# Issuing the broadcast of the relative-position bias table earlier, from another SBUF buffer

## The diff under test

The DMA that broadcasts brow into bias_d is issued right after ScalarE has copied inv_rms out of PSUM, before it makes the indexer's key (high_key); before, it was issued in the midst of the indexer, after the relus of step 12. brow lies elsewhere: in R3 + 35 KB, where the values v of the last two blocks of tokens are written later. So ScalarE waits for the end of the DMA before it writes the first of those two (b == NT - 2).

```diff
-    brow = at("brow", [A_HEADS, 3 * P], F32, RX + 8 * KB)
+    brow = at("brow", [A_HEADS, 3 * P], F32, R3 + 35 * KB)
...
             act.activation(inv_rms[:, hf * HALF:(hf + 1) * HALF], ps[:, 6 + hf, :], ACT.Copy).then_inc(inv_ready, 1)
+        act.wait_ge(bias_row, 1)
+        act.dma_start(bias_d, brow[:, :].unsqueeze(1).to_broadcast([A_HEADS, P, 3 * P])).then_inc(bias_out, 16)
         high_key(0)
         high_key(1)
...
             if name == "score":
                 relus(a, b)
             else:
+                if b == NT - 2:
+                    act.wait_ge(bias_out, 16)
                 values_out(name, a, b)
             if i in (7, 11):
                 high(C_AV + 2 + (i == 11))
-            if i == 12:
-                act.wait_ge(bias_row, 1)
-                act.dma_start(bias_d, brow[:, :].unsqueeze(1).to_broadcast([A_HEADS, P, 3 * P])).then_inc(bias_out, 16)
```

## The computation

```python
il = jnp.einsum('bthd,bsd->bths', qib, k_idx).astype(jnp.float32) * IDX_DIM ** -0.5
score = jnp.einsum('bth,bths->bts', wb.astype(jnp.float32), jax.nn.relu(il))
score = jnp.where(causal[None], score, -jnp.inf)
_, idx = lax.top_k(score, topk)
...
bias = rel_table[t5_bucket(q_pos[None, :, None] - idx)].astype(jnp.float32)
logits = jnp.einsum('bthd,btkhd->bthk', qb, k_sel).astype(jnp.float32) * dh ** -0.5
logits = logits + jnp.moveaxis(bias, -1, -2)
```

## Baseline

| | |
|---|---|
| median of 3 runs | 1008.28 us |
| lowest and highest | 1003.76 and 1008.56 us |
| the profiled execution | 1008.28 us, span 1006.2 us |
| TensorE (PE) busy | 963.6 us, 96% of the span |
| VectorE (DVE) busy | 640.3 us, 64% |
| ScalarE (ACT) busy | 530.7 us, 53% |
| GpSimd (POOL) busy | 343.6 us, 34% |
| DMA queue q1 (loads and stores of SyncE) | 68496 packets, 81.33 MB, 25.1% of 16 engines' span |
| DMA queue q10 (those of ScalarE) | 1416 packets, 1.63 MB, 1.4% |

### One profiled run, no edit

The page is one execution under the profiler, slowest core; times in us unless marked ns, Lnnn a source line. Parts: engine busy times, 40 slices in busy tenths (PEclk is TensorE's granted clock), DMA queues, the critical chain, the costliest instruction groups (busy, mean ns, idle before and its releaser), DMA issues.

```text
span 1006.2 us, 15059 instructions
## 1 busy us (share of the span) xinstructions
PE 963.6 (96%) x5650; PEld 784.5 (78%) x5650; DVE 640.3 (64%) x1100; ACT 530.7 (53%) x909; POOL 343.6 (34%) x437
## 2 busy tenths in 40 slices
PE   7999999999998999899998979999999999999997
PEld 5888898888776777676766758888888888888885
DVE  5348899399798935446363634674649393989252
ACT  6647687867664344545454743333355372775211
POOL 0012364366776535432321651110422231225200
PEclk9999998999999999999999889999999999999999
DMA  9415321001332332330111543222212111113062
GB/s 352 152 43 76 61 55 42 2 21 53 95 95 63 96 125 66 126 95 22 33 47 45 205 144 126 85 83 83 84 45 61 42 46 59 42 36 123 10 209 83
DMA packets 69982, 83.88 MB, mean 83 GB/s; under 512 B 3432, under 2 KB 52632, under 8 KB 69912
## 3 DMA queue, kind: packets, MB, share of 16 engines
q1 hardware_dynamic: 68496, 81.33, 25.1%
q10 hardware_dynamic: 1416, 1.63, 1.4%
HBM read 64.07 MB, written 18.35 MB: 82 GB/s over the span
## 4 chain that ended last, share of the span: by engine, by line
PE 57%; DVE 5%; ACT 2%; issue 2%; DMA 1%; POOL 1%; DVEq 0%; POOLq 0%; ACTq 0%
PE ps L1746 16%; PE ps L1747 16%; PE ps L1748 15%; PE ps L2017 3%; PE ps L2001 3%; PE ps L1858 1%; ACT pT L1107 1%; DMA g_two<-gla_d 1%; PE ps L1859 1%; PE ps L1860 1%; DMA gla_d<-g_two 1%; POOL g_two L775 1%; PE ps L2080 1%; DVE tmp L1615 1%; DVE xt L1620 0%
## 5 line engine op out<-in xcount | busy, mean ns | idle before, releaser
L1746 PE MATMUL ps<-hH,wH 128*128 128x512 f32 (+1 forms) x356 | 141.1, 396 | 0.9 <-DVE scaled L1496 0.9
L1748 PE MATMUL ps<-hH,wL 128*128 128x512 f32 (+1 forms) x356 | 135.7, 381 | 0.0
L1747 PE MATMUL ps<-hL,wH 128*128 128x512 f32 (+1 forms) x356 | 135.6, 381 | 0.0
L1746 PE MATMUL ps<-h1H,w_slot_H 128*128 128x512 f32 x256 | 99.8, 390 | 0.0
L1748 PE MATMUL ps<-h1H,w_slot_L 128*128 128x512 f32 x256 | 99.6, 389 | 0.0
L1747 PE MATMUL ps<-h1L,w_slot_H 128*128 128x512 f32 x256 | 99.6, 389 | 0.0
L1359 DVE TENSOR_SCALAR_CACHE_REDUCE junk<-score,cand 128x768 bf16<-128x768 f32 (+3 forms) x128 | 96.6, 810 | 1.1
L671 POOL TENSOR_TENSOR wL<-raw,wH 128x1024 fp32r<-128x1024 f32 x28 | 70.2, 2512 | 56.8 <-ACT wH L863 56.4
L668 POOL TENSOR_TENSOR w_slot_L<-raw,w_slot_H 128x1024 fp32r<-128x1024 f32 x16 | 41.4, 2587 | 125.0 <-ACT w_slot_H L859 125.0
L1746 PEld LDWEIGHTS ps<-hH,wH 128*128 128x128 f32 x356 | 67.0, 188 | 16.8 <-issue 5.2
L1746 PE MATMUL ps<-wH,hH 128*128 128x256 f32 x256 | 76.7, 300 | 3.0 <-ACT bv L947 2.4
(11 more groups left out here) (287 smaller groups left out, 2363.6 us busy)
## 6 DMA issues: line engine op xcount, KB each, us to landing
raw<-in_even_w_in SPq DMA_DIRECT2D x28, 512.0 KB, 4.1
raw<-in_odd_w_in SPq DMA_DIRECT2D x16, 512.0 KB, 4.0
xt<-in_x_cols SPq DMA_DIRECT2D x8, 512.0 KB, 8.5
xn<-in_x SPq DMA_DIRECT2D x8, 512.0 KB, 9.9
gate_d<-gst SPq DMA_DIRECT2D x16, 256.0 KB, 2.1
raw_row<-in_even_w_out SPq DMA_DIRECT2D x8, 512.0 KB, 3.3
xt<-in_x SPq DMA_DIRECT2D x8, 512.0 KB, 3.5
x_d<-xt SPq DMA_DIRECT2D x8, 512.0 KB, 2.6
```

The costliest lines, as they stand in the source:

```text
L1746: pe.matmul(dst, lH, rH, start=k == 0, stop=False)
L1747: pe.matmul(dst, lH, rL, start=False, stop=False)
L1748: return pe.matmul(dst, lL, rH, start=False, stop=k == nk - 1)
```

## Expected

The prediction took TensorE to set the pace where the change acts; no work added or removed, no gain from earlier landing, and about 1 us lost to a late weight load summed to about +1 us: 1009 us, range 1004 to 1013.

## On the chip

The edit cost 0.87% of the run time.

The changed kernel took 1012.92 us (median of 7 runs, 1011.7 to 1020.07), the kernel before 1007.57 us (median of 7, 1002.43 to 1008.75). The ratio is 1.0087 with a 95% interval of 1.0056 to 1.0116: slower by 0.9%. These two medians alone are 5.35 us, or 0.5%, apart; against the median of the 17 executions of the kernel before beside the experiments, 1005.14 us, the changed kernel's median is 0.8% higher. The profiled execution took 1012.06 us with a span of 1010.0 us.

The account below looks back on a forecast made before the run.

Parts of the forecast that it names:

- TensorE bounds this stretch: In 40 to 100 us TensorE sets the pace, busy 19.89 to 20.00 of every 20 us; ScalarE mostly waits for it.
- the issue costs ScalarE nothing: After the inv_rms copy at 39.11 us: 1.27 us issue, ScalarE delayed 0.4 us or less, which TensorE doesn't feel.
- even tripled: Copies of ikH and ikL, issued at 43 and 44 us: tripled from 2.9 and 3.6 us, still in time for 56.96 us.
- The late weight load: Load issued at 50.40 us lands near 73 us, wanted at 70.50 us: ScalarE stalls about 2.3 us, TensorE loses about 1.
- The new wait ahead of v and the later readers: Wait before the v copy at 106.89 us already satisfied; bias_d readers start only at 361.3 us, so earlier landing gains nothing.
- The strongest rival: Weight load lands near 77 us with the transfer's end; ScalarE stalls 6.5 us, all stays: 1015 us; slower overall got 0.17.
- another step: The step on the new wait ahead of v: the early transfer, running from 41 us on, would end near 74 us.
- filled the DMA: In the kernel before, the bias transfer filled the DMA up to about 110 us, taking 33 us.

## Afterwards

### Why the prediction was wrong

I had forecast no measurable change, 1009 us, with one microsecond lost to a late weight load. The kernel became slower by 0.9% (medians 1012.92 against 1007.57 us, which alone are 0.5% apart; ratio 1.0087, interval 1.0056 to 1.0116). **The cause is that the early broadcast of the bias table slows ikL, the copy within SBUF of the low part of the indexer's key, and TensorE, which sets the pace, stands 7.8 us waiting for it.** With the broadcast issued behind that copy and everything else of the change kept, the ratio to the kernel before is 1.0009 (0.9985 to 1.0033); with the early issue alone, old buffer and no new wait, it is 1.0099 (1.0061 to 1.0136).

- **That TensorE bounds this stretch: right.** It was busy 20.00 of 20 us in 40 to 60 us before. That is why the price is the full wait: the evictions of the indexer's head products and of v are still 8.2 us late at 115 us.
- **That the issue costs ScalarE nothing: right.** The issue took 1.28 us on its queue, and the next activation came after the same 0.85 us wait for VectorE as before.
- **That the copies of the indexer's key (ikH and ikL, its high and low part) would be in time "even tripled": wrong, and the step that failed.** I had 3.6 us for ikL alone, and a limit of tripling that no row gave: 43.76 us plus 10.8 us is 54.6 us, ahead of the 56.96 us at which TensorE read them. ikL took 21.2 us, nearly six times as long. The only row on contention showed weight loads going from 4.0 to 22.4 us, a factor of 5.6. Applied to ikL it gives 20 us and a landing near 64 us, 7 us too late. The measured one was 65.0 us. The factor was in my own rows, and I used it for the weight loads and not for the copies.
- **Two copies on one queue: not weighed.** ikH, issued first, landed after 7.3 us, in time. The issue of ikL itself took 4.37 us instead of 0.59 us, and that of the small load behind it 4.36 instead of 0.60 us. SyncE's program is a chain as well, and these issues slowed it: the first weight load went out at 52.58 instead of 50.40 us.
- **The late weight load, a stall of 2.3 us of which TensorE loses 1: it didn't happen in the changed kernel, and was too small where it did.** The load landed at about 76.0 us, 3 us later than forecast, but TensorE's own wait had moved ScalarE's need for that block from 70.50 to 78.71 us, so the late load was hidden. With the broadcast issued at 47.21 us, between the copies and the loads, it came out: the load needed about 30 us, ScalarE stalled for 11.06 us and TensorE for 11.1 us, and the kernel took 1016.41 us (ratio 1.0115). TensorE has next to nothing in hand there: 11.06 us of ScalarE's stall became 11.1 us of its own. In both kernels the two weight loads landed only when the broadcast was over: at 76.0 and 77.5 us against about 75 us in the changed one, at 80.1 and 81.6 us against just under 80 us in the other. In the kernel before the first of the two landed at 99.9 us, with the broadcast going on until about 111 us.
- **The new wait ahead of v and the later readers: right.** The wait never shows, and the reads of the bias table (near<-bias_d, first at 366.3 us) gain nothing from the earlier landing.
- **The strongest rival, 1015 us by a weight load that lands only with the end of the broadcast: near in size, wrong in transfer.** That mechanism exists (1016.41 us with the broadcast between copies and loads), but the changed kernel's loss runs over ikL. That 1015 us is near 1012.92 us is luck. The rival took 77 us for the end of the broadcast where another step took 74 us; it ended near 75 us.

What the trace shows of the broadcast's load on the DMA engines: with only the broadcast running, from 64 to 76 us of the kernel that issues it at 55 us, the DMA share (the mean of the 16 DMA engines) stands at 0.45, with 51 GB/s:

```profile
64.00:68.00 4.00, 4.00 (x30) 2.92 (x29) 2.29 (x4) 1.64 (x4) 1.48 (x4) 1.00 0.45 51
68.00:72.00 4.00, 4.00 (x30) 2.92 (x29) 2.97 (x4) 3.41 (x8) 0.00 (x0) 1.00 0.45 51
72.00:76.00 4.00, 4.00 (x39) 3.35 (x38) 2.99 (x4) 2.75 (x6) 2.10 (x2) 1.00 0.45 51
```

The forecast's "filled the DMA" is more than the kernel before shows, whose share in 80 to 100 us is 0.59 with the weight loads in it. A steady share just under a half would fit eight of the 16 DMA engines filled and eight empty; the traces do not tell the DMA engines apart, so this reading is argued and not shown. The Trainium skill, DMA: Bandwidth & Descriptors, section "Why a DMA increments its semaphore by 16 and not by 1", says that a DMA is split over the largest number of engines up to 16 that divides the slowest dimension of both sides, which for 8 heads would be 8, an estimate by that rule; the trace agrees, as its share of 0.45 is near 8 of 16. If it is so, the mean misleads: the DMA engines seem half free, while a transfer spread over all of them has to end with its part on the filled ones.

Why ikL in particular took 21.2 us stays open. From 52 to 56 us the traffic of the changed kernel sank to 53 GB/s, about what the broadcast alone moves, while ikL was outstanding, and rose only then:

```profile
52.00:56.00 4.00, 4.00 (x35) 3.87 (x34) 0.70 (x2) 0.77 (x2) 1.37 (x1) 1.00 0.46 53
56.00:60.00 4.00, 1.15 (x11) 1.06 (x10) 0.38 (x2) 0.00 (x0) 0.00 (x0) 0.82 0.76 132
60.00:64.00 4.00, 0.00 (x0) 0.00 (x0) 0.00 (x0) 0.00 (x0) 0.00 (x0) 0.50 0.77 140
```

The packets, MB and share of SyncE's queue (q1) and of the broadcast's (q10) in the changed kernel, in 50.6 to 57 us and in 57 to 65 us:

```profile
q10 hardware_dynamic: 210, 0.32, 44.7%
q1 hardware_dynamic: 16, 0.01, 0.5%
...
q1 hardware_dynamic: 1134, 0.79, 44.6%
q10 hardware_dynamic: 189, 0.29, 31.2%
```

ikL is 0.26 MB, so at most a small part of it had moved by 57 us: the copy waited and then ran. The Trainium skill, same page, section "Queues, rings and completion order", has each DMA engine take turns between queues by whole packets of several descriptors. By that rule a few descriptors of ikL could wait behind many of the broadcast, but no run here separates it from a wait before the descriptors reach the engines, to which the issues of 4.37 us point. SyncE's queue moved data again at about 57.2 us, just after its first weight load had been issued (56.86 us), and with half of the broadcast early at about 55.4 us, with that issue ending at 55.46 us and the first half of the broadcast at about the same time; that is a coincidence in time and no shown cause. With half of the broadcast early ikL took 16.2 us and TensorE waited 2.9 us, which shows a dependence on how much is early, and not which of the two it is.

### What to carry to other kernels

Before a long transfer is moved to an earlier place, list every transfer that is in flight in its new window with the time at which its reader wants it, and stretch each by the factor that the trace shows for a transfer beside the one that moves (here 5.6, and the weight loads of the runs show even more than 7: 29.8 against 4.0 us), not by a guessed one. Place it behind the short copies and the loads that a busy engine waits for: issued at 55 us it cost nothing that could be measured, at 39.7 us 0.9% and at 47 us 1.1%. And a stall that disappears from the trace may only be hidden behind another: removing the wait for ikL by a later issue at 47 us brought out the weight load.

### What the runs showed of the hardware

- A broadcast from 8 partitions to device memory ran at 51 GB/s and a DMA share of 0.45, and a 512 KB load issued on the other queue while it had some 18 us or more to run took 20 to 30 us instead of 4.0 us; a copy of 256 KB within SBUF 21.2 instead of 3.6 us.
- Beside the broadcast, issued on ScalarE's queue, the issue of a DMA on SyncE's queue lengthened from 0.59 to 4.37 us where another stood just ahead of it. The first one beside a broadcast kept its length (0.53 us for ikH at 43.19 us), and so did the weight loads of the kernel before that were issued alone at 78.25 and 88.57 us (0.37 us each).
- TensorE's granted clock fell to the lower level in its pause (0.50 in 60 to 64 us) and was back at 1.00 in the row from 72 us on. Before, with no pause, that place also had a short stretch at the lower level (0.76 and 0.81 in 56 to 64 us).
